# Strassen's seven products on the first four K chunks of eight gate/up passes, in a transformer layer on one core

## Chip, core, metric

One core of a Trainium2 chip runs the whole layer as one program. The metric is the device time of one execution in microseconds (us). Engines are named as in the profile: PE (TensorE matmuls), PEld (its weight loads), ACT (ScalarE), DVE (VectorE), POOL (GpSimd) and SP (SyncE, which here only issues DMAs).

## What is computed

A layer of width 2048 on 256 tokens: a SwiGLU feed-forward block, an attention block, a second feed-forward block, a gated embedding. The part that matters here is the feed-forward block, which runs twice:

```
def swiglu(x, w_gate, w_up, w_down):
    return (jax.nn.silu(x @ w_gate) * (x @ w_up)) @ w_down

f = swiglu(rmsnorm(h, g_ffn1_pre[i]), w_ffn1_gate[i], w_ffn1_up[i], w_ffn1_down[i])
h = h + 0.5 * rmsnorm(f, g_ffn1_post[i])
```

`w_gate` and `w_up` are 2048 x 5632, `w_down` is 5632 x 2048, all float32.

## The kernel before

**Products in three parts.** Every float32 operand is split into a rounded part (`high`) and the difference (`rest`), both in the matmul type fp32r. A product of two 128-row chunks is three matmuls into the same bank, 128x128 by 128x512: high by high, high by rest, rest by high (lines 679 to 681 in `products`, 663 to 665 in `group_product`).

**Passes and slots.** A feed-forward stage has `FB` = 11 passes `i`. A pass makes 512 columns of the hidden layer: first the gate block (8 slots), then the up block (8 slots). A slot is two K chunks of the weight (128 x 2 x 512 floats, 512 KB). The tokens are two tiles of 128, so a slot is 2 tiles x 2 chunks x 3 = 12 matmuls, and a pass is 192. The gate block accumulates in one pair of banks (`even`), the up block in the other (`odd`). Pass 0 is written out, passes 1 to 10 are a loop on every engine (`ffn` of each engine's part; lines 449, 1279 and 1723 are the loops of SP, ACT and DVE).

**The path of a weight slot.** SP issues its load into one of `RING` = 4 places of `raw` (line 430), as soon as the slot four before has been split. ACT casts it to `w_high` (line 1162) once PE is done with the slot four before. DVE subtracts and writes `w_rest` (line 1551). PE waits for that (`w_rest_done`). So every engine takes the slots in the one order that is written in the program, and SP's queue, ACT and DVE each do one thing after another.

**What else a pass does.** When PE ends a pass, DVE multiplies the two halves (`gate_up`, line 1685) and writes the product of pass `i` as 32x32 transposed blocks (`squares_of`, line 1694). Then SP moves the blocks to their places with 16 small DMAs from SBUF to SBUF (`move_hidden`, line 442; 32 KB each). They stand in SP's queue between the gate slots and the up slots of the next pass, behind a wait for `squares_ready`:

```
with sp.Fori(1, FB) as i:
    load_block(n0 + 2 * KS * i, wg, KS, NB * i)
    move_hidden(i, f)
    load_block(n0 + KS + 2 * KS * i, wu, KS, NB * i)
```

ACT and DVE split the moved blocks into `h_high` and `h_rest` later in that pass (lines 1267, 1702).

**Strassen's form exists already** in the down projection (`down`, `PAIR_ORDER`): for a group of four K chunks and two column blocks it makes seven products of half the height instead of eight. Four use sums of parts of the activations, and the weight operands of some are sums of weight blocks that DVE adds (lines 1570 to 1575). The seven partial sums are put together by DVE in the banks (`fix_odd`, lines 1769 to 1774, and `fix_even`, 1780 and 1781).

Of the kernel before, what the change touches and what calls it, by code (L numbers as in the profile page):

```python
# [16 lines left out]
F32 = mybir.dt.float32  # L17
F32R = mybir.dt.float32r
# [20 lines left out]
def layer_program(nc, x, p, g_ffn1_pre, w_ffn1_gate, w_ffn1_up, w_ffn1_down, g_ffn1_post,  # L39
# [34 lines left out]
    def group(i, inner):  # L74

        own = [(kind, None, i) for kind in ("b11", "sum1", "b22", "sum3", "sum2", "b21", "sum4")]
        return inner[0:1] + own[0:1] + inner[1:2] + own[1:3] + inner[2:3] + own[3:6] + inner[3:4] + own[6:]

    G0 = 2 * GROUPS
    PAIR_ORDER = (plains(0, G0, G0 + 5) + group(0, plains(0, G0 + 5, G0 + 9)) + group(1, plains(1, G0, G0 + 4))  # L80
# [24 lines left out]

    S_DOWN1 = S_FFN1 + 2 * KS * FB
# [4 lines left out]
    S_DOWN2 = S_FFN2 + 2 * KS * FB  # L111
    S_PROJ = S_DOWN2 + PAIR_OPS * (NBD // 2)
# [90 lines left out]
    def lag(n):  # L203

        return LAG * ((n >= S_QKV) + (n >= S_PROJ))

# [22 lines left out]
    with ExitStack() as ctx:  # L229
# [12 lines left out]
        def sem(name):  # L242
            return ctx.enter_context(nc.semaphore(name))
# [50 lines left out]
        turns_to = where[0]  # L294
        assert turns_to <= nc.sbuf_usable_end
        where[0] = turns_from
        z = sb("z", [P, T, ZW])
# [95 lines left out]
        chain_landed = [sem("chain_landed0"), sem("chain_landed1")]  # L393
        sum_ready = sem("sum_ready")
        combined, comb_high, comb_rest = sem("combined"), sem("comb_high"), sem("comb_rest")
        first_copied, fixed_odd, fixed_even = sem("first_copied"), sem("fixed_odd"), sem("fixed_even")
# [27 lines left out]
        def _(sp):  # L424
# [21 lines left out]
            def ffn(n0, wg, wu, f, s0=0):  # L446
                load_block(n0, wg, KS, 0, s0=s0)
                load_block(n0 + KS, wu, KS, 0)
                with sp.Fori(1, FB) as i:
                    load_block(n0 + 2 * KS * i, wg, KS, NB * i)  # L450
                    move_hidden(i, f)
                    load_block(n0 + KS + 2 * KS * i, wu, KS, NB * i)

# [195 lines left out]
        def _(pe):  # L649
            def group_product(n, kind, i, o, first, last):  # L650

                pe.wait_ge(w_rest_done, n + 1)
                wh, wr = w_high[:, n % RING], w_rest[:, n % RING]
                for c in range(CPS):
                    if kind in MIXED_AT:
                        m, at = MIXED_AT[kind], slice(c * P, (c + 1) * P)
                        xh, xr = x_high[:, CB * i + m, at], x_rest[:, CB * i + m, at]
                    else:

                        chunk, at = CB * i + c + (0 if kind == "b11" else CPS), slice(P if kind == "sum4" else 0,  # L660
                                                                                      S if kind == "sum4" else P)
                        xh, xr = h_high[:, chunk, at], h_rest[:, chunk, at]
# [230 lines left out]
            def ffn(n0, b0, u_x, u_h, f):  # L893
# [12 lines left out]
                if not f:  # L906
                    turn_gains()
                with pe.Fori(1, FB) as i:
                    n = n0 + 2 * KS * i
                    pe.wait_ge(silu_ready, f * FB + i)  # L910
# [236 lines left out]
        def _(act):  # L1147
# [16 lines left out]
            def high_down(n0, f, j, t):  # L1164
# [4 lines left out]
                if kind in RING_KINDS:  # L1169
                    at, k = ring_item(j, t)  # L1170
                    act.wait_ge(w_landed[k], 4 * (n0 - LAG * f + at) - 4 * k + 16)
                    src = raw[:, k]
# [75 lines left out]

            def ffn(n0, b0, u_h, job, f, between=None):
                def silu(i):  # L1250
                    act.wait_ge(w_used, n0 + KS + 2 * KS * i)
                    for t in range(T):
# [17 lines left out]

                late = LAG * f
                ahead(n0, KS - RING, RING - 1)
                act.wait_ge(rstd_ready, factors_up_to(job))
                silu(0)
                for m in range(KS + 1):
                    ahead(n0, KS - 1 + m, 1)
                    if between and m < 6:
                        between(m)
                with act.Fori(1, FB) as i:
                    n = n0 + 2 * KS * i  # L1280
                    ahead(n, 0, KS - 1, late=late)
# [255 lines left out]
        def _(dve):  # L1537
# [141 lines left out]

            def ffn(n0, b0, u_h, job, f):  # L1680
                def gate_up(i):
                    dve.wait_ge(w_used, n0 + 2 * KS + 2 * KS * i)
                    dve.wait_ge(silu_ready, f * FB + 1 + i)
# [31 lines left out]

                ahead(n0, KS - RING, KS + RING - 1)
# [5 lines left out]
                ahead(n0, 2 * KS - 1, 1)  # L1722
                with dve.Fori(1, FB) as i:
                    n = n0 + 2 * KS * i
                    squares_of(i)
# [440 lines left out]
```

## Time and profile before

| what | us |
|---|---|
| median of 3 runs (lowest to highest) | 1882.97 (1881.42 to 1884.64) |
| the profiled execution, its own time | 1885.05 |
| its span, first to last instruction | 1883.3 |
| PE busy in that span, 8562 matmuls | 1862.1 |
| DVE busy | 1251.0 |
| ACT busy | 943.0 |
| mean granted clock of TensorE | 0.999 |

A busy PE in the profile only says that some matmul was in flight: matmuls overlap, and the time from one start to the next is what counts. "Idle before" is idle time of an engine in front of an instruction, with what ended it. SP's instructions are listed as SPq: the time that its queue takes to issue.

### The profile page before, as it was taken

The page shows a single profiled execution, that of the slowest core. Times are in us where ns is not written, and L with a number is a line of the kernel's source. Part 1 is how long each engine was busy: PE and PEld are TensorE (multiplying, and loading weights), DVE is VectorE, ACT ScalarE, POOL GpSimd, SP SyncE. Part 2 cuts the span into 40 slices and gives each one's busy share as a digit, 9 for nine tenths or more (in the row PEclk, how much of TensorE's full clock was granted, in tenths as well). Part 3 has the DMA queues.
Part 4 walks back from the last instruction along what each step waited for, and adds up shares of the span by engine and source line. Part 5 has one row for each costly group of instructions (what it writes and reads, how often), then busy time and mean ns, then how long its engine had stood idle before and what let it go on. Part 6 is the DMA issues. An engine that isn't in the chain of part 4 may idle for free.

```text
span 1883.3 us, 24348 instructions
## 1 busy us (share of the span) xinstructions
PE 1862.1 (99%) x8562; PEld 1531.2 (81%) x8562; DVE 1251.0 (66%) x1400; ACT 943.0 (50%) x1239; POOL 114.0 (6%) x162
## 2 busy tenths in 40 slices
PE   9999999999999999999999999999999999999998
PEld 7888888888778877888888888888888877788886
DVE  5555555455698788777896755555555559968765
ACT  6444444444455556555565644444444445555663
POOL 1000000000000001012651100000000000000010
PEclk9999999999999999999999999999999999999999
DMA  7666666666566555655556566666666666565654
GB/s 258 202 203 207 203 194 193 199 220 210 178 212 215 196 196 177 198 170 164 154 182 201 164 211 208 203 203 207 202 203 193 193 217 206 186 220 200 207 190 145
DMA packets 214116, 371.55 MB, mean 197 GB/s; under 512 B 16592, under 2 KB 41632, under 8 KB 213664
## 3 DMA queue, kind: packets, MB, share of 16 engines
q1 hardware_dynamic: 213040, 367.20, 61.4%
q10 hardware_dynamic: 1008, 3.46, 0.5%
q8 instruction: 41, 0.67, 0.1%
q14 instruction: 27, 0.22, 0.0%
HBM read 358.01 MB, written 2.10 MB: 191 GB/s over the span
## 4 chain that ended last, share of the span: by engine, by line
PE 89%; DVE 8%; DMA 3%; ACT 0%; issue 0%; POOL 0%; SPq 0%; DVEq 0%; POOLq 0%; ACTq 0%
PE bank L679 27%; PE bank L681 26%; PE bank L680 26%; DVE w_rest L1564 4%; DMA branch<-in_w_ffn_down 2%; PE bank L665 1%; PE bank L664 1%; PE bank L663 1%; PE bank L1019 1%; DMA raw<-in_w_ffn_down 1%; PE bank L785 1%; PE bank L1048 1%; PE bank L1030 1%; DVE branch L1572 0%; DVE x_rest L1759 0%; DVE branch L1570 0%
## 5 line engine op out<-in xcount | busy, mean ns | idle before, releaser
L1551 DVE TENSOR_TENSOR w_rest<-raw,w_high 128x1024 fp32r<-128x1024 f32 x486 | 596.0, 1229 | 465.9 <-ACT w_high L1162 462.7
L1162 ACT CAST w_high<-raw 128x1024 fp32r<-128x1024 f32 x486 | 509.4, 1051 | 635.0 <-PE bank L681 494.0
L679 PE MATMUL bank<-w_high,x_high 128*128 128x512 f32 (+1 forms) x1912 | 745.9, 390 | 0.7 <-DVE x_rest L1990 0.2
L681 PE MATMUL bank<-w_high,x_rest 128*128 128x512 f32 (+1 forms) x1912 | 741.1, 388 | 0.0
L680 PE MATMUL bank<-w_rest,x_high 128*128 128x512 f32 (+1 forms) x1912 | 740.6, 387 | 0.0
L679 PEld LDWEIGHTS bank<-w_high,x_high 128*128 128x128 f32 x1912 | 359.1, 188 | 74.6 <-issue 2.1
L681 PEld LDWEIGHTS bank<-w_high,x_rest 128*128 128x128 f32 x1912 | 359.0, 188 | 74.2
L680 PEld LDWEIGHTS bank<-w_rest,x_high 128*128 128x128 f32 x1912 | 359.2, 188 | 71.7
L1180 ACT CAST w_high<-raw 128x1024 fp32r<-128x1024 f32 x136 | 142.0, 1050 | 121.1 <-PE bank L681 99.1
L1564 DVE TENSOR_TENSOR w_rest<-raw,w_high 128x1024 fp32r<-128x1024 f32 x136 | 165.3, 1221 | 37.6 <-ACT w_high L1180 35.9
L679 PE MATMUL bank<-w_high,h_high 128*128 128x512 f32 x448 | 176.5, 394 | 9.8 <-DVE w_rest L1564 9.8
L681 PE MATMUL bank<-w_high,h_rest 128*128 128x512 f32 x448 | 174.6, 390 | 0.0
L680 PE MATMUL bank<-w_rest,h_high 128*128 128x512 f32 x448 | 174.5, 389 | 0.0
L1180 ACT CAST w_high<-branch 128x1024 fp32r<-128x1024 f32 x72 | 75.8, 1053 | 76.7 <-DVE branch L1570 25.5
L679 PEld LDWEIGHTS bank<-w_high,h_high 128*128 128x128 f32 x448 | 84.1, 188 | 34.0 <-issue 15.0
L681 PEld LDWEIGHTS bank<-w_high,h_rest 128*128 128x128 f32 x448 | 84.1, 188 | 17.8
L590 POOL TENSOR_SCALAR msq<-stat 128x1 f32<-128x1 f32 x20 | 6.4, 318 | 1523.3 <-ACT junk L1191 1518.3
L680 PEld LDWEIGHTS bank<-w_rest,h_high 128*128 128x128 f32 x448 | 84.1, 188 | 16.8
L1564 DVE TENSOR_TENSOR w_rest<-branch,w_high 128x1024 fp32r<-128x1024 f32 x72 | 86.8, 1221 | 7.3 <-ACT w_high L1180 6.0
L663 PE MATMUL bank<-w_high,x_high 128*128 128x512 f32 x128 | 49.8, 389 | 0.0
L664 PE MATMUL bank<-w_rest,x_high 128*128 128x512 f32 x128 | 49.8, 389 | 0.0
L665 PE MATMUL bank<-w_high,x_rest 128*128 128x512 f32 x128 | 49.8, 389 | 0.0
(214 smaller groups left out, 1297.9 us busy)
## 6 DMA issues: line engine op xcount, KB each, us to landing
raw<-in_w_ffn_up SPq DMA_DIRECT2D x176, 512.0 KB, 4.5
raw<-in_w_ffn_gate SPq DMA_DIRECT2D x174, 512.0 KB, 4.4
raw<-in_w_ffn_down SPq DMA_DIRECT2D x144, 512.0 KB, 4.5
raw<-in_w_qkv SPq DMA_DIRECT2D x68, 512.0 KB, 3.9
raw<-in_w_o SPq DMA_DIRECT2D x32, 512.0 KB, 4.3
raw<-in_w_ple_gate SPq DMA_DIRECT2D x32, 512.0 KB, 4.0
branch<-in_w_ffn_down SPq DMA_DIRECT2D x30, 512.0 KB, 5.5
branch<-branch SPq DMA_DIRECT2D x320, 32.0 KB, 1.9
```

The lines of the kernel that those rows point to most:

```text
L663: nc.tensor.matmul(o[:], xh, wh[:, c, :], start=first and c == 0, stop=False)
L664: nc.tensor.matmul(o[:], xh, wr[:, c, :], start=False, stop=False)
L665: ins = nc.tensor.matmul(o[:], xr, wh[:, c, :], start=False, stop=last and c == CPS - 1)
L679: nc.tensor.matmul(o[:, 0:width], xh, wh, start=first and c == 0, stop=False, skip_group_check=go_on)
L680: nc.tensor.matmul(o[:, 0:width], xh, wr, start=False, stop=False, skip_group_check=go_on)
L681: ins = nc.tensor.matmul(o[:, 0:width], xr, wh, start=False, stop=last and c == chunks - 1, skip_group_check=go_on)
L785: ins = nc.tensor.transpose(b[:, (c * T + t) * P:(c * T + t + 1) * P], src(t, c), ident[:])
L1019: ins = nc.tensor.matmul(head_bank[h][:, at:at + keys], (q_rest if n == 2 else q_high)[:, q0:q0 + P], (k_rest if n == 1 else k_high)[:, 0: ...
L1162: nc.scalar.copy(slot(n, k)[0], raw[:, k]).then_inc(w_high_done, 1)
L1180: nc.scalar.copy(w_high[:, n % RING], src).then_inc(w_high_done, 1)
L1551: nc.vector.tensor_tensor(to_rest, raw[:, k], to_high.bitcast(F32), ALU.subtract).then_inc(w_rest_done, 1)
L1564: nc.vector.tensor_tensor(w_rest[:, n % RING], src, w_high[:, n % RING].bitcast(F32), ALU.subtract).then_inc(w_rest_done, 1)
```

## The change

Passes 1 to 8 (`MIX_FROM` = 1 to before `MIX_TO` = 9) of both feed-forward stages get a new order of work. The first four K chunks (two slots of the gate block, two of the up block) are no longer four slots of 12 matmuls but Strassen's seven operations of 6 matmuls, with the gate block and the up block as the two column blocks. The other slots stay ("plain"). A pass is then 19 operations, in the order that `MIX_ORDER` gives: plain gate slots 2 and 3, plain up slot 2, `b11`, plain up slot 3, `sum1`, `b22`, plain gate slot 4, `sum3`, `sum2`, `b21`, plain gate slot 5, `sum4`, plain gate slots 6 and 7, plain up slots 4 to 7.

- The four sums of parts of `x` are made once for each stage (`combine`, `combine_rest`, in pass 0) and kept in `mix_high`, `mix_rest`.
- Two weight blocks (gate slot 0, up slot 0) are loaded into `mix_chain` outside the ring of four. DVE turns them into the sums, with four additions in a pass.
- DVE combines the products with six operations on the banks (`fix_odd`) and two (`fix_even`), as in `down`.
- Passes 1 to 8 are written out instead of looped; passes 9 and 10 stay a loop.
- The 16 moves stand in SP's queue ahead of the load of plain gate slot 4.

```diff
+    MIX_FROM, MIX_TO = 1, FB - 2
+    MIX_ORDER = (plains(0, 2, 4) + plains(1, 2, 3) + [("b11", None, 0)] + plains(1, 3, 4)
+                 + [(kind, None, 0) for kind in ("sum1", "b22")] + plains(0, 4, 5)
+                 + [(kind, None, 0) for kind in ("sum3", "sum2", "b21")] + plains(0, 5, 6) + [("sum4", None, 0)]
+                 + plains(0, 6, KS) + plains(1, 4, KS))
...
             def ffn(n0, wg, wu, f, s0=0):
                 load_block(n0, wg, KS, 0, s0=s0)
                 load_block(n0 + KS, wu, KS, 0)
-                with sp.Fori(1, FB) as i:
-                    load_block(n0 + 2 * KS * i, wg, KS, NB * i)
...
+                for q in FFN_RING[2 * KS:]:
+                    kind, which, s, i = FFN_OPS[q]
...
+                    if q == ffn_at(i) + MIX_PLACE["plain", 0, 4]:
+                        move_hidden(i, f)
+                    r = FFN_RING_AT[q]
+                    before = FFN_RING[r - RING]
+                    if FFN_OPS[before][0] == "plain":
+                        sp.wait_ge(w_rest_done, n0 + before + 1)
...
+                    sp.dma_start(raw[:, r % RING], src).then_inc(w_landed[r % RING], 16)
...
+                for q in range(2 * KS, len(FFN_OPS)):
+                    kind, which, s, i = FFN_OPS[q]
...
+                    if kind == "plain":
+                        pe.wait_ge(w_rest_done, n0 + q + 1)
...
+                    else:
+                        own = kind in ("b11", "sum1", "sum2", "sum3")
+                        group_product(n0 + q, kind, 0, target[kind], own, own or kind == "b22",
+                                      x_high, x_rest, mix_high, mix_rest)
...
+                def rest_mix(q):
...
+                    dve.wait_ge(w_high_done, n + 1)
+                    nc.vector.tensor_tensor(w_rest[:, n % RING], src, w_high[:, n % RING].bitcast(F32), ALU.subtract
+                                            ).then_inc(w_rest_done, 1)
+                    if kind == "b11":
+                        dve.wait_ge(mix_landed[1], 16 * (groups + 1))
+                        nc.vector.tensor_tensor(turns, turns, other, ALU.add).then_inc(mix_sum_ready, 1)
...
+                for q in range(2 * KS, len(FFN_OPS)):
+                    i = FFN_OPS[q][3]
+                    t = q - ffn_at(i)
+                    if t == 0:
+                        squares_of(i)
+                    if t == MIX_T_EVEN:
+                        fix_even(i)
+                    if t == MIX_OPS - 1:
+                        gate_up(i)
+                    rest_mix(q + RING)
+                    if t == MIX_T_ODD:
+                        fix_odd(i)
+                    if t == MIX_T_MOVED:
+                        rest_moved(i)
```

What this does to the order, at the two places that the prediction speaks of.

SP's queue, the loop body of a pass of the kernel before, from the last two gate slots on (`branch<-branch` are the moves):

```order
L430 DMA raw<-in_w_ffn_gate 128x2x512
L428 REGISTER_ALU
L430 ISA [waits w_rest_done]
L430 DMA raw<-in_w_ffn_gate 128x2x512
L442 DMA branch<-branch 32x2x128 [waits squares_ready]
L442 DMA branch<-branch 32x2x128 x15
L428 REGISTER_ALU
L430 DMA raw<-in_w_ffn_up 128x2x512 [waits w_rest_done]
```

and SP's queue of one of the new passes, from its first load on:

```order
L522 DMA raw<-in_w_ffn_gate 128x2x512 [waits w_rest_done] x2
L522 DMA raw<-in_w_ffn_up 128x2x512 [waits w_rest_done] x3
L483 DMA branch<-branch 32x2x128 [waits squares_ready]
L483 DMA branch<-branch 32x2x128 x15
L522 DMA raw<-in_w_ffn_gate 128x2x512 [waits w_rest_done] x3
L522 DMA raw<-in_w_ffn_gate 128x2x512 [waits mix_sum_ready]
L522 DMA raw<-in_w_ffn_gate 128x2x512 [waits w_rest_done]
```

Before, eight loads of a pass stood ahead of the moves; now five do (gate slots 2 and 3, up slots 2 and 3, `b22`), and the first behind them is gate slot 4.

DVE around the end of a pass, in the loop of the kernel before (the transposes are the head of the loop body, the products of the halves its foot; here the foot, then the head):

```order
L1685 SCALAR_TENSOR_TENSOR branch<-bank,rstd,branch 128x512 [waits silu_ready]
L1685 SCALAR_TENSOR_TENSOR branch<-bank,rstd,branch 128x512
L1549 REGISTER_ALU
L1551 TENSOR_TENSOR w_rest<-raw,w_high 128x1024 [waits w_high_done]
...
L1694 STREAM_TRANSPOSE branch<-branch 128x512 [waits hidden_ready]
L1694 STREAM_TRANSPOSE branch<-branch 128x512
```

and between two of the new passes:

```order
L1840 SCALAR_TENSOR_TENSOR branch<-bank,rstd,branch 128x512 [waits silu_ready,w_used]
L1840 SCALAR_TENSOR_TENSOR branch<-bank,rstd,branch 128x512
L1884 TENSOR_TENSOR w_rest<-mix_chain_70,w_high 128x1024 [waits w_high_done]
L1888 TENSOR_TENSOR mix_chain_70<-mix_chain_70,mix_chain_71 128x1024 [waits mix_landed1]
L1849 STREAM_TRANSPOSE branch<-branch 128x512 [waits hidden_ready]
L1849 STREAM_TRANSPOSE branch<-branch 128x512
```

One addition of 128x1024 now stands ahead of the transposes on which the moves wait.

## Rows read from the trace of the kernel before

**Rows 1.** The page: busy time, the granted clock in slices, the chain that ended last.
```profile
PE 1862.1 (99%) x8562; PEld 1531.2 (81%) x8562; DVE 1251.0 (66%) x1400; ACT 943.0 (50%) x1239; POOL 114.0 (6%) x162
PEclk9999999999999999999999999999999999999999
PE 89%; DVE 8%; DMA 3%; ACT 0%; issue 0%; POOL 0%; SPq 0%; DVEq 0%; POOLq 0%; ACTq 0%
```

**Rows 2.** Busy time by engine in two passes: us, PE, PEld, DVE, ACT, POOL, clock, DMA.
```profile
98.00:141.52 43.52, 43.52 (x193) 36.04 (x192) 23.24 (x22) 18.84 (x19) 0.00 (x0) 1.00 0.64 205
141.52:185.04 43.52, 43.52 (x193) 36.04 (x192) 23.24 (x22) 18.81 (x19) 0.00 (x0) 1.00 0.65 205
```

**Rows 3.** PE in order of time, ends of two blocks: start us, us, instruction.
```profile
98.23 0.39 PE L679 MATMUL bank<-w_high,x_high 128*128 128x512 f32 x1
...
119.99 0.39 PE L679 MATMUL bank<-w_high,x_high 128*128 128x512 f32 x1
```

**Rows 4.** SP's queue in order of time, in the pass that begins at 98.23.
```profile
98.23 3.36 SPq L430 DMA_DIRECT2D raw<-in_w_ffn_gate  x2
102.30 10.23 SPq L442 DMA_DIRECT2D branch<-branch  x16
112.85 7.83 SPq L430 DMA_DIRECT2D raw<-in_w_ffn_up  x6
```

**Rows 5.** ACT in order of time, same pass.
```profile
109.36 1.05 ACT L1162 CAST w_high<-raw 128x1024 fp32r<-128x1024 f32 x1 [1.72 <-PE bank L681]
116.69 1.05 ACT L1162 CAST w_high<-raw 128x1024 fp32r<-128x1024 f32 x1 [6.28 <-DMA raw<-in_w_ffn_up]
```

**Rows 6.** DVE in order of time, same pass.
```profile
98.52 1.41 DVE L1685 SCALAR_TENSOR_TENSOR branch<-bank,rstd,branch 128x512 f32<-128x512 f32 x2 [0.45 <-PE bank L681]
99.84 1.22 DVE L1551 TENSOR_TENSOR w_rest<-raw,w_high 128x1024 fp32r<-128x1024 f32 x1
100.97 1.30 DVE L1694 STREAM_TRANSPOSE branch<-branch 128x512 f32<-128x512 f32 x2
...
117.78 3.75 DVE L1551 TENSOR_TENSOR w_rest<-raw,w_high 128x1024 fp32r<-128x1024 f32 x3 [6.11 <-ACT w_high L1162]
```

**Rows 7.** All 320 moves and all loads of L430: issue ns min/median/max; us from issue to landing.
```profile
L442 SPq DMA_DIRECT2D branch<-branch x320: 585/597/750, 58.4 to 1506.0; - x160
...
DMA to landing us min/median/max: 1.8/1.9/2.8
...
DMA to landing us min/median/max: 3.5/4.4/7.4
```

**Rows 8.** What PE waited for in all, by line: us, times, longest.
```profile
PE bank L679 <- DVE w_rest L1564: 9.8, 12, 1.3
```

**Rows 9.** DVE in the down projection: a weight split, six operations on the banks, a split.
```profile
593.31 1.23 DVE L1564 TENSOR_TENSOR w_rest<-raw,w_high 128x1024 fp32r<-128x1024 f32 x1 [1.49 <-ACT w_high L1180]
594.45 0.68 DVE L1769 TENSOR_TENSOR branch<-bank,branch 128x512 f32<-128x512 f32 x1
...
598.42 1.22 DVE L1564 TENSOR_TENSOR w_rest<-raw,w_high 128x1024 fp32r<-128x1024 f32 x1
```

**Rows 10.** Busy time by engine, 10 us of the first half of a down projection.
```profile
530.00:540.00 10.00, 8.95 (x40) 7.12 (x39) 10.00 (x10) 6.00 (x6) 0.00 (x0) 1.00 0.37 128
```

**Rows 11.** The last matmul of the span, and the granted clock behind it.
```profile
1874.28 0.39 PE L681 MATMUL bank<-w_high,x_rest 128*128 128x512 f32 x1
...
1874.80:1877.60 2.80, 0.00 (x0) 0.00 (x0) 1.95 (x3) 1.31 (x3) 0.51 (x2) 1.00 0.78 300
1877.70:1880.00 2.30, 0.00 (x0) 0.00 (x0) 2.06 (x4) 0.00 (x0) 0.14 (x1) 0.50 0.20 77
```

**Rows 12.** PE's first microseconds, in order of time.
```profile
1.52 2.93 PE L831 MATMUL bank<-ident 128*128 128x128 f32 x12 [1.52 <-POOL ident L576]
...
6.43 1.05 PE L841 MATMUL bank<-w_high,x_high 128*128 128x512 f32 x2
7.31 0.63 PE L841 MATMUL bank<-w_rest,x_high 128*128 128x512 f32 x2
7.78 0.40 PE L841 MATMUL bank<-w_high,x_rest 128*128 128x512 f32 x1
```

More of the change, by code:

```diff
@@ L448, in ffn, with part, chain_load @@
                 load_block(n0 + KS, wu, KS, 0)
-                with sp.Fori(1, FB) as i:
-                    load_block(n0 + 2 * KS * i, wg, KS, NB * i)
+                def part(w, i, s):
+                    return rows(w)[:, CPS * s:CPS * s + CPS, NB * i:NB * (i + 1)]
+                def chain_load(i, b):
+                    if i > MIX_FROM:
+                        sp.wait_ge(w_rest_done, n0 + ffn_at(i - 1) + MIX_PLACE["sum3" if b else "sum4"] + 1)
+                    else:
+                        sp.wait_ge(mix_rest_ready, f + 1)
+                    sp.dma_start(mix_chain[b][:], part(wu if b else wg, i, 0)).then_inc(mix_landed[b], 16)
+                for q in FFN_RING[2 * KS:]:
+                    kind, which, s, i = FFN_OPS[q]
+                    for b, end in ((0, "sum4"), (1, "sum3")):
+                        for j in range(MIX_FROM, MIX_TO):
+                            if q == (ring_after(ffn_at(j - 1) + MIX_PLACE[end]) if j > MIX_FROM else FFN_RING[2 * KS]):
+                                chain_load(j, b)
+                    if q == ffn_at(i) + MIX_PLACE["plain", 0, 4]:
[4 more added lines that the diff above has]
+                        sp.wait_ge(w_rest_done, n0 + before + 1)
+                    else:
+                        sums = 4 * (f * (MIX_TO - MIX_FROM) + FFN_OPS[before][3] - MIX_FROM)
+                        sp.wait_ge(mix_sum_ready, sums + MIX_SUM_AT["sum2" if FFN_OPS[before][0] == "b22" else "sum4"])
+                    if kind == "plain":
+                        src = part(wu if which else wg, i, s)
+                    else:
+                        src = part(wu if kind == "b22" else wg, i, 1)
+                    sp.dma_start(raw[:, r % RING], src).then_inc(w_landed[r % RING], 16)
+                n1 = n0 + len(FFN_OPS) - 2 * KS * MIX_TO
+                with sp.Fori(MIX_TO, FB) as i:
+                    load_block(n1 + 2 * KS * i, wg, KS, NB * i)
                     move_hidden(i, f)
-                    load_block(n0 + KS + 2 * KS * i, wu, KS, NB * i)
+                    load_block(n1 + KS + 2 * KS * i, wu, KS, NB * i)
             def down(n0, w, gain, f):
@@ L649, in _, with group_product @@
         def _(pe):
[L650 removed]
+            def group_product(n, kind, i, o, first, last, high=h_high, rest=h_rest, mh=x_high, mr=x_rest):
                 pe.wait_ge(w_rest_done, n + 1)
@@ L907, in ffn @@
                     turn_gains()
-                with pe.Fori(1, FB) as i:
-                    n = n0 + 2 * KS * i
+                target = {"b11": P_FIRST, "b22": odd[0], "b21": even[0], "sum4": even[1],
+                          "sum1": P_SUM1, "sum2": P_SUM2, "sum3": P_SUM3}
+                for q in range(2 * KS, len(FFN_OPS)):
+                    kind, which, s, i = FFN_OPS[q]
+                    t = q - ffn_at(i)
+                    done = f * (MIX_TO - MIX_FROM) + i - MIX_FROM
+                    if t == 0:
+                        pe.wait_ge(silu_ready, f * FB + i)
+                    if t == MIX_PLACE["plain", 1, 2]:
+                        pe.wait_ge(hidden_ready, f * FB + i)
+                    if kind == "b11" and i == MIX_FROM:
+                        pe.wait_ge(turn_rest, u_x + XU)
+                        if not f:
+                            pe.wait_ge(gain_T_ready, 2)
+                    elif kind == "b11":
+                        pe.wait_ge(mix_even_fixed, done)
+                    if kind == "sum1" and i == MIX_FROM:
+                        pe.wait_ge(mix_rest_ready, f + 1)
+                    if t == MIX_PLACE["plain", 1, 4]:
+                        pe.wait_ge(mix_odd_fixed, done + 1)
+                    if kind == "plain":
+                        pe.wait_ge(w_rest_done, n0 + q + 1)
+                        pair = odd if which else even
+                        for tile in range(T):
+                            ins = products(n0 + q, tile, (n0 + q) % RING, x_high, x_rest, CPS * s, pair[tile], s == 2,
+                                           s == KS - 1 or (which == 1 and tile == 1 and s == 3),
+                                           go_on=which == 1 and s >= 4)
+                        ins.then_inc(w_used, 1)
+                    else:
+                        own = kind in ("b11", "sum1", "sum2", "sum3")
+                        group_product(n0 + q, kind, 0, target[kind], own, own or kind == "b22",
+                                      x_high, x_rest, mix_high, mix_rest)
+                n1 = n0 + len(FFN_OPS) - 2 * KS * MIX_TO
+                with pe.Fori(MIX_TO, FB) as i:
+                    n = n1 + 2 * KS * i
                     pe.wait_ge(silu_ready, f * FB + i)
@@ new lines, in fix_even @@
+                def fix_even(i):
+                    dve.wait_ge(w_used, n0 + ffn_at(i) + MIX_T_EVEN + 1)
+                    nc.vector.tensor_tensor(even[0][:], even[0][:], mix_first, ALU.add)
+                    nc.vector.tensor_tensor(even[1][:], even[1][:], mix_left, ALU.subtract).then_inc(mix_even_fixed, 1)
+                ahead(n0, KS - RING, RING)
+                combine()
+                for q in range(KS, 2 * KS - 1):
+                    rest_mix(q + RING)
+                    if q == KS + 1:
+                        combine_rest()
```

147 lines of the change are left out of this document (131 added, 16 removed).

## The prediction

> **What bounds the kernel now.** I read the page first [rows 1]: PE is busy for 99% of the span at full clock, 89% of the chain that ended last is PE. In a stretch of such a kernel the number of matmuls counts, as long as nobody makes PE wait. Then two passes [rows 2]: each takes 43.52 us for 192 matmuls, so a matmul costs 43.52 / 192 = 0.2267 us from start to start, a slot of 12 takes 2.72, and DVE (23.24) and ACT (18.84) have half of the pass to spare. What PE waited for in all is 9.8 us, nearly all on DVE in the down projections [rows 8]. So fewer matmuls should pay in full, and the question is only whether they get their operands in time. For that I followed one pass through the queues [rows 3 to 6], and this is what the reader is to see there. All times from here on count from the pass's first matmul, at 98.23:
>
> - +0.29 DVE multiplies the halves of the old pass, then splits one weight slot, then transposes; SP starts the 16 moves at +4.07 and has issued the last at +14.30. They cost 10.23 / 16 = 0.64 us each in SP's queue, and it is the issue that costs, since each has landed 1.9 us after its issue began [rows 7].
> - In these 10 us SP issues no weights. The first load behind the moves goes out at +14.62, ACT casts it at +18.46, DVE has split it at 117.78 + 1.23 (its 3.75 for three, spaced 1.26) = 119.01, that is +20.78.
> - PE has slots 0 to 7 in hand until then, 8 x 2.72 = 21.76, and starts slot 8 at 119.99, +21.76. The cover is 0.98 us. PE shows no wait here, but the moves are hidden with one microsecond to spare, 20 times in the program.
>
> **The change, part by part.**
>
> *Matmuls.* Four slots of 12 become seven operations of 6: 48 - 42 = 6 fewer in a pass, 6 x 0.2267 = 1.36 us. For 2 x 8 = 16 passes that is 96 matmuls, 21.8 us. A pass of nothing but matmuls takes 186 x 0.2267 = 42.16.
>
> *DVE.* 19 splits instead of 16 and 4 additions, 7 x 1.14 (a split of this size starts 1.14 after the one before, 594.45 - 593.31, [rows 9]) = 8.0; six operations on the banks 598.42 - 594.45 = 3.97 [rows 9], two more by the same rate 1.3. With the 23.24 of before that is 36.5 us in a pass of 42.16 or more. It fits, though no longer with much room; ACT gets 3 casts of 1.05 and a small copy more, 18.84 + 3.8 = 22.6, which hides. The sums of `x` are made in pass 0, where half of DVE is free, once in a stage: nothing on the path. 14 loads through the ring and two outside it are 16 blocks of 512 KB, as before. Written-out code costs nothing either: the down projections are written out already, and PE waits there for DVE alone [rows 8].
>
> *The moves.* This is the term that decides. Their wait and their 16 issues now stand behind five loads of the pass instead of eight. What PE can do without a load from behind them is gate slots 2 and 3, up slots 2 and 3 (4 x 2.72) and `b11`, `sum1`, `b22` (3 x 1.36): 14.96 us, where it was 21.76. The work ahead of the load is no shorter. DVE has one addition more ahead of the transposes, +1.14; the written-out queue saves the gap of 0.32 between the last move and the load (112.53 to 112.85, [rows 4]), of which I take 0.2. So gate slot 4 is split at 20.78 + 1.14 - 0.2 = +21.7 and PE, which wants it at +14.96, stands still for **6.8 us in each of the 16 passes**. Behind it the other three loads follow at once, as in [rows 6], and PE goes on with 27.2 us of work. The pass takes 14.96 + 6.8 + 27.2 = 48.9, which is 43.5 + 5.4. Bounds: the first load lands between 3.5 and 4.4 us after its issue [rows 7] where it took 3.84, so the loss is 5.4 with -0.4 and +0.6. Sum: 16 x 5.4 = **86 us slower**, of which the saving of 21.8 is already taken off.
>
> *Behind the stall.* The thinnest place is the split of gate slot 7: after the stall DVE makes seven splits and one addition (9.1 us), then the six operations (3.97), then this split, from +20.6 on: done at about +34.8, and PE wants it at +35.4. It fits by half a microsecond. The new waits have more: PE needs the six operations for up slot 4 at +38.1, they are done at +33.7; the two for the gate banks and ACT's silu behind them take 2.6 us while PE has four up slots, 10.9. In the first half of a down projection, where DVE is 100% busy, PE waits up to 1.3 us for a group [rows 8, 10]; this bounds what it could cost here: 0 to 1.3 a pass, 0 to 21 us in all. I take 0, since outside that stretch DVE has 6 us of room.
>
> *The clock.* PE has no stall of this length in the trace of before, its longest wait is 1.3 [rows 8]. One place shows what a long one does: the last matmul starts at 1874.28, at 1877.60 the granted clock is still at its upper level, 2.4 GHz, and from 1877.70 it is at half, 1.2 GHz [rows 11]. That was some 3 us after PE's work had ended, and 6.8 is more than twice that. So I expect the clock to fall in every stall. What it costs until it is back: at the start of the program two 128x512 matmuls take 0.44 each (6.43 to 7.31), from 7.31 on 0.235 [rows 12], so half level it is, and PE's first matmul was at 1.52, 5.7 us before. At half level the work of t us takes 2t. The bounds are 0 (the clock does not fall) and 5.7 / 2 = 2.85 us lost a stall; I take 2.2, nearer to the start of the program, where PE also had small pauses. 16 x 2.2 = 35 us.
>
> The Trainium skill, TensorE: Matmul & The Clock Gate, section HAM oscillation — how this bites in real kernels, tells of a kernel whose PE waits for a DMA in every K tile, falls back to half rate in each wait and pays anew at each tile. The trace of before has only the one fall at its end; by the page the term of 35 us stands, by waits that the trace shows within the program it would be 0.
>
> **Sum.** 1883 + 86 + 35 = 2004. The profiled execution took 1885.05, its span 1883.3, the median of the runs is 1882.97, 0.1% lower; I start from the median, as the terms are differences.
>
> **Rivals.**
>
> *The clock stays.* The stall comes as worked out, PE resumes at full rate: 1883 + 86 = 1969. For it: the trace has no fall within the program. Against it: the fall at its end [rows 11].
>
> *The moves don't hold the load: faster.* The place is the same, the first load behind the moves. The point from which it decides: from the moves' start (+5.2) to a split slot 4 there are 14.96 - 5.2 = 9.8 us, of which load, cast and split take 6.2 (20.78 - 14.62), so 16 issues must be done in 3.6, 0.22 each. Then a pass takes 42.16 and the program 1883 - 22 = 1861. Against it: not one of 320 issues took under 0.585 [rows 7]. The Trainium skill, DMA: Bandwidth & Descriptors, section Issuing engines are not separate DMA queues, says that the time to initiate a DMA is usually small beside the DMA itself. By that rule this rival would win; the row has 0.64 to issue against 1.9 to land, with 16 in a row, and I go by the row.
>
> *DVE takes back the gain.* The moves are hidden, but DVE makes PE wait up to 1.3 us in each pass, as in the down projections: 1861 + 21 = 1882, no change. Against it: the half of a microsecond above, and it needs the moves hidden too. Together with the stall it adds up to 21 to 2004.
>
> *The change does less than it says.* The order of PE's instructions has 6 matmuls fewer in a pass, so the saving itself is there.
>
> **Chances.** Stall and falling clock 0.62, stall at full clock 0.26, faster 0.08, no change 0.02, worse than all this 0.02. Runs of before lie within 0.1% of their median, so about 0.2% can be told from no change. Faster 0.08, same 0.02, slower 0.90. The range goes from the second case with its lower bound (1969 - 6, and some room for moves that are issued a little faster, 16 x 0.6 = 10: 1953) to the first with the clock's upper bound, the load's and half of DVE's (1883 + 96 + 46 + 5 = 2030).
>
> **What would show it.** In the changed kernel's trace: PE idle 16 times in front of a gate slot, put down to DVE's split, about 6.8 us each and 109 us in all; ACT idle before that cast with the DMA as releaser, 9 to 10 us; SP's 16 moves 10.2 us long, followed at once by a load; a mixed pass of 49 to 51 us; passes 9 and 10 at 43.5 as before; the granted clock at half level for some microseconds behind each stall. Wrong I am if SP's moves start earlier than 5 us into the pass or are issued faster, if PE's wait is under 3 us, or if the clock shows full in those passes (then the second case).

## The result: 7.2% slower, by stalls where the prediction had them

The changed kernel takes 2018.34 us (median of 4 runs, 2017.0 to 2020.3), the kernel before 1883.81 beside it (1881.42 to 1885.5): ratio 1.0716, 95% interval 1.0702 to 1.0731. The prediction was 2004, range 1953 to 2030, slower.

The page of the changed kernel, the same lines as [rows 1]:

```profile
span 2015.5 us, 22976 instructions
PE 1876.5 (93%) x8466; PEld 1532.8 (76%) x8466; DVE 1458.0 (72%) x1652; ACT 996.6 (49%) x1305; POOL 114.3 (6%) x162
PEclk9899999999999999999999989999999999999999
PE 67%; DVE 14%; SPq 8%; DMA 8%; ACT 2%; issue 1%; POOL 0%; ACTq 0%; DVEq 0%; POOLq 0%
```

PE has 96 matmuls fewer, and yet more busy time, since it ran some of them slowly: two digits of the clock show an 8 where every one was a 9. On the chain that ended last PE falls from 89% to 67%, and SP's queue, which had 0%, has 8%. The waits say where (engine, line, what was waited for: us in total, times, longest):

```profile
ACT w_high L1403 <- DMA raw<-in_w_ffn_gate: 184.0, 20, 12.1
...
PE bank L754 <- DVE w_rest L1884: 116.0, 17, 8.8
...
PE bank L754 <- DVE w_rest L1713: 10.3, 14, 1.1
```

The last row is the old wait of the down projections, 9.8 in [rows 8]. The 116.0 are new. Where each of the two comes from is read in one pass, the one that begins at 161.89. First SP's queue (start us, us, instruction):

```profile
115.33 11.12 SPq L483 DMA_DIRECT2D branch<-branch  x16
126.50 6.79 SPq L522 DMA_DIRECT2D raw<-in_w_ffn_gate  x5
...
167.01 10.19 SPq L483 DMA_DIRECT2D branch<-branch  x16
177.25 6.67 SPq L522 DMA_DIRECT2D raw<-in_w_ffn_gate  x5
```

The moves start 5.12 us into the pass, are issued in 10.19, and the first load behind them goes out at +15.36. ACT, ahead of the cast of that load, then DVE, ahead of its split (in brackets: idle time before it, and what ended it):

```profile
170.31 1.05 ACT L1403 CAST w_high<-raw 128x1024 fp32r<-128x1024 f32 x1 [1.67 <-PE bank L756]
181.22 1.04 ACT L1403 CAST w_high<-raw 128x1024 fp32r<-128x1024 f32 x1 [9.87 <-DMA raw<-in_w_ffn_gate]
```

```profile
173.67 1.22 DVE L1891 TENSOR_TENSOR mix_chain<-mix_chain,raw 128x1024 f32<-128x1024 f32 x1
182.30 1.23 DVE L1884 TENSOR_TENSOR w_rest<-raw,w_high 128x1024 fp32r<-128x1024 f32 x1 [7.42 <-ACT w_high L1403]
```

And PE, from the last matmul ahead of gate slot 4 on, and at the end of the first pass of the block:

```profile
56.81 0.47 PE L754 MATMUL bank<-w_high,x_high 128*128 128x512 f32 x1 [1.74 <-DVE w_rest L1884]
...
176.63 0.39 PE L740 MATMUL bank<-w_high,mix_rest 128*128 128x512 f32 x1
183.58 0.80 PE L754 MATMUL bank<-w_high,x_high 128*128 128x512 f32 x1 [6.57 <-DVE w_rest L1884]
184.18 0.63 PE L755 MATMUL bank<-w_rest,x_high 128*128 128x512 f32 x1
184.60 0.63 PE L756 MATMUL bank<-w_high,x_rest 128*128 128x512 f32 x1
...
187.59 0.43 PE L754 MATMUL bank<-w_high,x_high 128*128 128x512 f32 x1
```

The page puts the wait down to DVE. But DVE itself was idle for 7.42 us ahead of this split, ACT for 9.87 ahead of the cast, and the load came late because SP was busy with the moves. The engine that a wait names is only the last link: walk back until one link is not idle.

Busy time by engine in stretches (us, PE, PEld, DVE, ACT, POOL, granted clock, DMA share, GB/s): a new pass, three pieces of it, and an old-style pass behind the eight new ones.

```profile
161.90:213.10 51.20, 44.63 (x189) 36.44 (x188) 35.78 (x37) 22.17 (x24) 0.00 (x0) 0.93 0.55 175
176.90:180.70 3.80, 0.12 (x1) 0.00 (x0) 0.00 (x0) 0.00 (x0) 0.00 (x0) 1.00 0.59 171
180.90:187.60 6.70, 4.02 (x10) 3.15 (x11) 5.30 (x5) 3.88 (x4) 0.00 (x0) 0.50 0.97 338
187.70:190.00 2.30, 2.30 (x12) 1.87 (x11) 0.71 (x2) 1.42 (x2) 0.00 (x0) 1.00 0.55 117
445.00:488.52 43.52, 43.52 (x194) 36.01 (x193) 27.94 (x30) 19.93 (x21) 0.00 (x0) 1.00 0.60 181
```

In the first 3.8 us of the stall no engine of the core does any work, and the DMA engines are busy for 0.59 of the time. Four microseconds into the stall the clock goes to its lower level (0.50, 1.2 GHz), and it stays there until 187.65, some four microseconds behind PE's return at 183.58. In these four microseconds matmuls start 0.43 us apart instead of 0.2267. The passes behind the new ones take 43.52, as in [rows 2].

**Where 132.2 us of span come from** (2015.5 - 1883.3), counted from matmul start to matmul start:

| term | us |
|---|---|
| 16 stalls at gate slot 4, 6.65 to 9.01, mean 7.30 | +116.9 |
| half rate behind them, 3.1 to 4.4 us of it each, half of that lost, mean loss 1.88 | +30.0 |
| the first matmul after each, 0.60 to the next instead of 0.43 (183.58 to 184.18) | +2.7 |
| a wait between passes 0 and 1 (54.8, until 56.81), and half rate behind it | +1.8 +1.7 |
| 96 matmuls fewer | -21.8 |
| last matmul to the end of the span: 9.67 instead of 8.98 | +0.7 |
| sum | 132.0 |

### The profile page after: what moved, and what is told of

Same layout as the page of the kernel before. It is cut to its first block, busy times and chain, and to the rows that moved or that the text cites. A ratio compares the mean times of both kernels' runs of the same rounds, so it can differ in the third digit from the quotient of the medians.

```text
span 2015.5 us, 22976 instructions
## 1 busy us (share of the span) xinstructions
PE 1876.5 (93%) x8466; PEld 1532.8 (76%) x8466; DVE 1458.0 (72%) x1652; ACT 996.6 (49%) x1305; POOL 114.3 (6%) x162
## 4 chain that ended last, share of the span: by engine, by line
PE 67%; DVE 14%; SPq 8%; DMA 8%; ACT 2%; issue 1%; POOL 0%; ACTq 0%; DVEq 0%; POOLq 0%
PE bank L754 19%; PE bank L755 19%; PE bank L756 18%; SPq L483 8%; DVE w_rest L1713 4%; DMA raw<-in_w_ffn_gate 3%; DMA branch<-in_w_ffn_down 3%; PE bank L738 3%; PE bank L740 3%; PE bank L739 3%; DVE w_rest L1884 2%; DVE branch L1840 1%; DVE branch L1849 1%; ACT w_high L1403 1%; DVE mix_chain L1888 1%
## 5 line engine op out<-in xcount | busy, mean ns | idle before, releaser
L754 PE MATMUL bank<-w_high,x_high 128*128 128x512 f32 (+1 forms) x1656 | 661.5, 399 | 116.9 <-DVE w_rest L1884 116.0
L755 PE MATMUL bank<-w_rest,x_high 128*128 128x512 f32 (+1 forms) x1656 | 652.3, 394 | 0.0
L756 PE MATMUL bank<-w_high,x_rest 128*128 128x512 f32 (+1 forms) x1656 | 651.8, 394 | 0.0
L754 PEld LDWEIGHTS bank<-w_high,x_high 128*128 128x128 f32 x1656 | 318.9, 193 | 190.3 <-DVE w_rest L1884 121.1
L1884 DVE TENSOR_TENSOR w_rest<-raw,w_high 128x1024 fp32r<-128x1024 f32 x224 | 270.4, 1219 | 235.4 <-ACT w_high L1403 233.9
L1403 ACT CAST w_high<-raw 128x1024 fp32r<-128x1024 f32 x224 | 235.3, 1051 | 408.5 <-DMA raw<-in_w_ffn_gate 184.0
L1700 DVE TENSOR_TENSOR w_rest<-raw,w_high 128x1024 fp32r<-128x1024 f32 x230 | 283.4, 1239 | 143.0 <-ACT w_high L1270 141.6
L756 PEld LDWEIGHTS bank<-w_high,x_rest 128*128 128x128 f32 x1656 | 317.7, 192 | 67.2
L755 PEld LDWEIGHTS bank<-w_rest,x_high 128*128 128x128 f32 x1656 | 318.9, 193 | 63.3
L1270 ACT CAST w_high<-raw 128x1024 fp32r<-128x1024 f32 x230 | 239.8, 1051 | 226.3 <-PE bank L756 195.9
L1288 ACT CAST w_high<-raw 128x1024 fp32r<-128x1024 f32 x136 | 141.8, 1051 | 119.7 <-PE bank L756 96.5
L1713 DVE TENSOR_TENSOR w_rest<-raw,w_high 128x1024 fp32r<-128x1024 f32 x136 | 165.2, 1220 | 35.5 <-ACT w_high L1288 33.9
L1403 ACT CAST w_high<-mix_chain 128x1024 fp32r<-128x1024 f32 x80 | 82.4, 1048 | 50.3 <-PE bank L756 48.5
L1884 DVE TENSOR_TENSOR w_rest<-mix_chain,w_high 128x1024 fp32r<-128x1024 f32 x80 | 96.3, 1220 | 11.5 <-ACT w_high L1403 11.5
```

The source lines that it names most:

```text
L754: nc.tensor.matmul(o[:, 0:width], xh, wh, start=first and c == 0, stop=False, skip_group_check=go_on)
L755: nc.tensor.matmul(o[:, 0:width], xh, wr, start=False, stop=False, skip_group_check=go_on)
L756: ins = nc.tensor.matmul(o[:, 0:width], xr, wh, start=False, stop=last and c == chunks - 1, skip_group_check=go_on)
L1270: nc.scalar.copy(slot(n, k)[0], raw[:, k]).then_inc(w_high_done, 1)
L1288: nc.scalar.copy(w_high[:, n % RING], src).then_inc(w_high_done, 1)
L1403: nc.scalar.copy(w_high[:, n % RING], src).then_inc(w_high_done, 1)
```

## Experiments

Two theories share the loss. **Q**: the moves in SP's queue hold the load of gate slot 4. **C**: each stall also costs a stretch at half clock. Against them stood **D** (DVE, which has 36 us of work in a pass, is late by itself) and **L** (the loads or the DMA engines are slow). The first four ran beside a kernel before of 1883.48, the others beside 1883.09.

**The moves three loads further back** (`moves_late`): again eight loads of a pass stand ahead of them. By the prediction's durations PE has 6 x 2.72 + 7 x 1.36 = 25.8 us in hand until the first load behind them is wanted, where the way to it takes some 21.7.

```diff
-                    if q == ffn_at(i) + MIX_PLACE["plain", 0, 4]:
+                    if q == ffn_at(i) + MIX_PLACE["plain", 0, 6]:
                         move_hidden(i, f)
```

> The changed kernel with one edit: the 16 moves stand in SP's queue ahead of the load of gate slot 6 instead of gate slot 4. Theory Q (SP's queue: the moves hold back the load of gate slot 4): the 16 waits of about 7 us go, and with them the half clock behind them; a mixed pass takes 42.2 us, where it takes 51.2 now; 2018 - 16 x 9.0 = 1874, and not over 1880. Rival D (DVE: its 36.5 us of work in a pass, in one order, is what PE waits for): the splits, additions and fixes are all still there, so the wait stays or only changes its place: 2000 to 2018. Rival L (the load itself is late, because 16 blocks and 16 moves share the DMA engines): the same bytes in the same pass, 2010 or more.

Measured: 1878.83 (1876.34 to 1881.12, 7 runs), ratio 0.9973 (0.9961 to 0.9984). One line undoes the whole loss and leaves the kernel 0.3% faster than before. SP's queue in a pass, then what PE waited for, then a stretch one pass long:

```profile
107.72 10.59 SPq L483 DMA_DIRECT2D branch<-branch  x16
118.36 1.10 SPq L522 DMA_DIRECT2D raw<-in_w_ffn_gate  x2
```

```profile
PE bank L754 <- DVE w_rest L1713: 9.3, 12, 1.1
...
PE bank L754 <- DVE w_rest L1884: 6.9, 8, 2.0
```

```profile
105.66:148.20 42.54, 42.42 (x187) 34.80 (x186) 35.56 (x37) 22.50 (x23) 0.00 (x0) 1.00 0.65 211
```

The moves cost the same 10 us in the queue, with as many loads, casts and splits; only what stands behind them has changed. So it is Q, and neither D nor L. The room is smaller than the 25.8 - 21.7 of above: with more loads ahead of them the moves begin at +6.6 in this pass (which begins at 101.09), and gate slot 6 is split at +23.7. Of the 116.0 us of waits 6.9 are left: one behind pass 0, as in the change, at gate slot 7 one of 1.1 and one of 2.2 in pass 1 of the two blocks, and five of 0.4 to 1.1, each in a pass whose moves took 10.8 us or more.

**The transposes earlier** (`turn_first`): the moves stay, but DVE transposes ahead of its split of `b11` and the first addition, so that the moves can start some 2 us sooner.

```diff
+                squares_of(MIX_FROM)
                 rest_mix(2 * KS - 1 + RING)
...
-                    if t == 0:
-                        squares_of(i)
...
                     if t == MIX_OPS - 1:
                         gate_up(i)
+                        if i + 1 < MIX_TO:
+                            squares_of(i + 1)
```

> The changed kernel with DVE's transposes ahead of the split of b11 and of the first addition, instead of behind them; SP's queue is as it was. Theory Q: the moves start 2 x 1.14 = 2.3 us earlier in the pass, so each of the 16 waits is 2.3 us shorter, 6.9 becomes 4.6; if the clock still falls in each, 2018 - 36 = 1982; if it falls no longer, 1952. Rival D: DVE does the same work in the same pass, 2018. Rival L: 2018.

Measured: 1989.29 (1987.99 to 1990.04), ratio 1.056 (1.0542 to 1.0577).

```profile
161.02 10.19 SPq L483 DMA_DIRECT2D branch<-branch  x16
171.25 1.10 SPq L522 DMA_DIRECT2D raw<-in_w_ffn_gate  x2
```

In the pass of these rows, which begins at 158.04, the load goes out at +13.21 instead of +15.36, and the stall is 4.45 us where the changed kernel has 6.73. Over the 16 the mean is 5.31, 2.0 less, about what the moves start earlier (Q). That is 32 us. Half rate takes 8.5 of it back, since it costs more here and not less, 2.41 us a stall instead of 1.88; 2.7 come on top from pass 0, where the wait is 0.75 and no fall follows it. That makes 26 of the 29 that came out, 7 short of what I expected; the other 3 were not taken apart. The clock falls nearer to PE's return, in seven of the stalls for 3.41 us that lie wholly behind it, in the others for 6.83 or more.

**The clock held up** (`kept_warm`): ahead of PE's wait for gate slot 4, 28 matmuls whose product nobody reads.

```diff
+                    if t == MIX_PLACE["plain", 0, 4]:
+                        for _ in range(28):
+                            nc.tensor.matmul(P_SUM3[:], x_high[:, 0, 0:P], x_high[:, 0:CPS, :].rearrange("p c s -> p (c s)"),
+                                             start=True, stop=True)
```

> The changed kernel with 28 more matmuls of 128x512 in each mixed pass, on parts of x that are there, into a bank that the next product overwrites, put ahead of PE's wait for gate slot 4: 6.35 us of work inside the stall. Theory C (about 30 us of the loss are the half clock behind the stalls): PE does not pause for more than 1 us, the clock stays at its upper level, the load comes no earlier, so 2018 - 30 = 1988. Rival (the half clock costs nothing, since something else sets the end of the pass): 2018. Rival (the extra work is paid in full): 2018 + 16 x 6.35 = 2120.

Measured: 1991.97 (1991.0 to 1993.62), ratio 1.0578 (1.0561 to 1.0596). Windows of a pass with its stall, then behind it:

```profile
170.00:177.50 7.50, 7.50 (x35) 6.21 (x34) 0.00 (x0) 0.72 (x1) 0.00 (x0) 1.00 0.54 169
178.90:186.00 7.10, 6.86 (x30) 5.68 (x31) 7.08 (x7) 5.26 (x6) 0.00 (x0) 1.00 0.79 247
```

The time without useful work is about the same (16 gaps of 7.47 us, counted as the stalls in the table), DVE is as idle in it, but behind it the clock is at its upper level where the changed kernel had 0.50. Of the 26.4 us between 2018 and 1992, 2.4 don't belong to the stalls: the wait behind pass 0 is 1.1 here, and no fall follows it. The other 24.0 are the price of the clock, less what this run pays itself, against 30.0 + 2.7 by the table. Of the difference 2.7 us are the longer gaps, 16 x (7.47 - 7.30), 1.7 the one fall that remained, and 1.7 the first matmul behind each gap, 0.335 to the next instead of 0.2267; 2.6 were not taken apart.

**The old kernel with its moves at the same place** (`before_early`): no Strassen; the moves stand ahead of the sixth gate load of a pass instead of behind the eighth.

```diff
-                    load_block(n0 + 2 * KS * i, wg, KS, NB * i)
+                    load_block(n0 + 2 * KS * i, wg, 5, NB * i)
                     move_hidden(i, f)
+                    load_block(n0 + 2 * KS * i, wg, KS, NB * i, s0=5)
```

> The kernel before, without any of Strassen's form, with the 16 moves ahead of gate slot 5 instead of behind gate slot 7: PE has 5 x 2.72 = 13.6 us in hand until a load from behind the moves is needed, where the trace of before has it split at 20.8. Theory Q: PE waits 7.2 us in each of 20 passes and the clock falls as in the changed kernel, about 1.9 us each: 1884 + 20 x 9.1 = 2066; without a fall 2028. Rival D: DVE has half of each pass free here, so nothing changes: 1884. Rival L: the same bytes at the same pace, 1884.

Measured: 2072.11 (2070.62 to 2073.3), ratio 1.1001 (1.0983 to 1.102).

```profile
PE bank L680 <- DVE w_rest L1552: 141.0, 20, 7.3
```

20 stalls of 6.9 to 7.5 us, by the same arithmetic as in the prediction: 20.78 until the first load behind the moves is split, less 5 x 2.72 = 13.6 of cover, is 7.2. The loss does not need Strassen's form at all, and the kernel before was one microsecond from it. The clock falls in each of the 20, in every second one for 10.24 us instead of 6.83; half rate costs 2.19 us a stall. The time lies 6 us above what I expected.

**Half the moves on another queue** (`moves_halved`): of the 16 moves of a new pass eight stay with SP, ACT issues the other eight after its cast of `b22`. As many moves, as many bytes.

```diff
-                for g in range(G):
+                for g in range(G // 2 if isinstance(i, int) else G):
...
+                    if t == 2:
+                        act.wait_ge(squares_ready, f * MOVED + i)
+                        for g in range(G // 2, G):
+                            for r in range(G):
+                                act.dma_start(moved[g * SQ:(g + 1) * SQ, :, r, :],
+                                              squares_out[r * SQ:(r + 1) * SQ, :, g * P:(g + 1) * P]
+                                              ).then_inc(moved_landed, 16)
```

> Eight of a mixed pass's 16 moves stay on SP's queue where the change has them, the other eight are issued by ACT after its cast of b22. Theory Q (SP's queue holds the load of gate slot 4 behind the moves): eight moves cost SP 8 x 0.64 = 5.1 us less, so the wait at gate slot 4 falls from 6.7 to 9.0 us to some 1.6 to 3.9, the mean by 5.1 us. A pass loses about 5.1 us and most of the 1.9 us that the half clock costs: 16 x 5.1 to 16 x 7.0 less than the change's 2018, so 1906 to 1937, 1915 if the clock falls after some of the waits only. Rival M (the wait is for the bytes of the moves or for their landing, not for their issue): as many moves, as many bytes, so the wait stays at 6.7 us or more and the time within 10 us of 2018.

Measured: 1916.03 (1912.14 to 1916.86), ratio 1.0168 (1.0152 to 1.0183). SP's queue and what PE waited for:

```profile
152.22 5.06 SPq L483 DMA_DIRECT2D branch<-branch  x8
157.33 7.10 SPq L522 DMA_DIRECT2D raw<-in_w_ffn_gate  x5
```

```profile
PE bank L754 <- DVE w_rest L1891: 37.7, 16, 4.3
```

So it is the time in the queue: with eight issues less in it a wait falls from (116.0 - 1.74) / 16 = 7.1 to 37.7 / 16 = 2.4 us, 4.7 less (5.1 expected), and 102 us of the 135 are gone. The clock falls behind four of the 16 waits, those of 3.1 us and more (start to start), and behind none of those of 1.7 to 2.8.

The Trainium skill, DMA: Bandwidth & Descriptors, section Issuing engines are not separate DMA queues, says that starting DMAs from several engines saves only the time on the sequencer, which is usually small beside the DMA. The first half is what this run shows; the second doesn't hold for 16 small moves in a row, 10.2 us of issue where one lands in 1.9.

**The first two loads into `mix_chain` later** (`late_chain`): `moves_late`, and these two, which wait for the sums of `x`, stand two ring loads further back.

```diff
-                            if q == (ring_after(ffn_at(j - 1) + MIX_PLACE[end]) if j > MIX_FROM else FFN_RING[2 * KS]):
+                            if q == (ring_after(ffn_at(j - 1) + MIX_PLACE[end]) if j > MIX_FROM else FFN_RING[2 * KS + 2]):
```

> moves_late, and the first two loads of the sums (mix_chain of the first mixed pass of each half) stand two ring loads later in SP's queue. Theory: what is left in moves_late of the change's stalls are one wait of 1.7 us after the first pass of FFN1 and one of 2.2 us in FFN2's, because these two loads hold SP until the sums are ready and the ring loads stand behind them; after each the clock is at half for 3.4 us, that is 1.7 us lost. Both go: 1.7 + 2.2 + 2 x 1.7 = 7.3 us less than moves_late's 1878.8, so 1871 to 1874. Rival: the wait is DVE's or ACT's own lateness behind the sums of pass 0; then it stays and the time is 1877 to 1881.

Measured: 1875.7 (1872.16 to 1878.66), ratio 0.996 (0.9947 to 0.9974). That is 2 us above what I expected, and the interval overlaps that of `moves_late`. The theory was half right. The wait behind pass 0 of the first block and the fall behind it are gone. But the 2.2 in the second block was not these loads' doing: it stands at gate slot 7 of pass 1, and it is now 0.85, while the same place in the first block has gone from 1.1 to 2.2. What happens there: ACT waits 3.3 us for the load of gate slot 6, the first behind the moves, DVE 3.1 for ACT, and then DVE's six operations on the banks stand ahead of the split of gate slot 7.

**DVE's room** (`dve_two_more`): `moves_late` with two more additions on DVE ahead of `fix_odd`.

```diff
+                    if t == MIX_T_ODD - 1:
+                        for _ in range(2):
+                            step(nc.vector.tensor_tensor(mix_parts[:].rearrange("p m c n -> p (m c n)"),
...
+                                                         ALU.add))
```

> moves_late with two more additions of 128x1024 on DVE in every mixed pass, ahead of fix_odd (their sums are never read). Theory: DVE has no room left between gate slots 4 and 7, so each addition, about 1.1 us, is paid in full there: 2.2 us x 16 = 35 us over moves_late's 1878.8, so 1905 to 1920, more if the clock falls in these waits (1.7 us each, up to 27 us more). Rival D0 (as the prediction took it, with half a microsecond of margin at gate slot 7 and room elsewhere): 1.7 us x 16 = 27 us over, 1900 to 1908. Rival R (the small waits left in moves_late are the ring's, and DVE has several us of room): 1877 to 1882.

Measured: 1902.52 (1900.4 to 1905.35), ratio 1.0098 (1.0082 to 1.0113), 23.7 more than `moves_late`. DVE, then PE at one of the waits:

```profile
122.77 2.48 DVE L1954 TENSOR_TENSOR mix_parts<-x_high,x_rest 128x1024 f32<-128x1024 f32 x2
125.28 1.23 DVE L1884 TENSOR_TENSOR w_rest<-raw,w_high 128x1024 fp32r<-128x1024 f32 x1
```

```profile
129.51 0.39 PE L756 MATMUL bank<-w_high,x_rest 128*128 128x512 f32 x1
131.66 0.50 PE L754 MATMUL bank<-w_high,x_high 128*128 128x512 f32 x1 [1.77 <-DVE w_rest L1884]
```

The additions take 125.28 - 122.77 = 2.5 us; PE waits 1.93 (start to start) in 14 of the 16 passes and 2.1 and 2.25 in the others. So 0.6 us were free there and the rest is paid in full. My theory of no room at all, 1905 and up, falls; the half microsecond of the prediction (rival D0) stands. Behind the 14 waits of 1.93 the clock did not fall.

**The reorderings together** (`late_best`): `late_chain` with the transposes of `turn_first`, and `fix_odd` behind the split of gate slot 7:

```diff
-                    if t == MIX_T_ODD:
+                    if t == MIX_T_ODD + 1:
                         fix_odd(i)
```

> late_chain, DVE's 32 transposes issued ahead of its split of b11 as in turn_first, and its correction of the odd product (fix_odd) behind the split of gate slot 7 instead of ahead of it. Theory: with the loads in time, DVE is what PE waits for next, 0.25 to 1.1 us at gate slots 6 and 7 of most mixed passes in moves_late; fix_odd behind the split takes these waits away, some 0.4 us x 16 = 6 us. So 1865 to 1870, against 1862 for no wait at all (before's time less 96 matmuls of 0.2267 us). Rival: the waits only move to the next split or to the bank that fix_odd frees, and the time is that of late_chain within 2 us; or the clock falls once in a pass at a new wait, 1.7 us each, and it is slower than late_chain by 10 us or more.

Measured: 1866.92 (1865.16 to 1869.67), ratio 0.9917 (0.9903 to 0.993): 0.8% faster than the kernel before, 7.5% than the change. SP's queue at two passes, what PE waited for, and a stretch one pass long:

```profile
105.90 10.55 SPq L483 DMA_DIRECT2D branch<-branch  x16
...
148.06 10.18 SPq L483 DMA_DIRECT2D branch<-branch  x16
```

```profile
PE bank L754 <- DVE w_rest L1713: 8.6, 12, 1.1
```

```profile
103.60:145.76 42.16, 42.16 (x188) 34.91 (x187) 35.71 (x37) 22.48 (x23) 0.00 (x0) 1.00 0.65 212
```

A pass is 148.06 - 105.90 = 42.16 us, the 186 matmuls of the prediction and nothing else. Apart from pass 1 of the first block (waits of 1.0 and 0.9), only the old waits of the down projections are left. The clock stays up within the program. Two edits separate this run from `late_chain`; what each of them gives was not measured.

## Why the prediction was right, and where its terms were off

*The saving.* 1.36 us a pass and 42.16 for a pass of nothing but matmuls: `late_best` shows this pass. In the change it is in the table, unseen behind the stalls.

*The moves.* This was the deciding term, and its steps hold: moves at +5.2 (5.12), 16 in 10.2 us (10.19), gate slot 4 split at +21.7 (21.64), wanted at +14.96, a stall of 6.8 (6.73). That is so in seven of the 16 passes, nearly every second one, with stalls of 6.65 to 6.96. In seven others the moves took 10.8 to 11.3, since single issues stand up to 1.74 us apart, and the stall was 7.25 to 7.93. The last two are the first new passes of the two blocks, 7.34 and 9.01 (below). So the mean is 7.30 and this term was 8 us too small. My bounds for the landing of the load behind the moves, 3.5 and 4.4, were the shortest and the median of [rows 7], whose longest is 7.4; that did no harm, since the 16 loads landed in 3.85 to 4.19.

What the slow seven have in common is a packet that the profile calls instruction, presumably the program's own code: the page counts 64 of them on q8 where the kernel before, with its passes in loops, has 41. The packets on the DMA queues (packets, MB, share) while the moves of a slow pass were issued, 115.3 to 126.5, and then of a fast one, 167.0 to 177.3:

```profile
q8 instruction: 1, 0.02, 0.7%
q14 instruction: 1, 0.01, 0.3%
...
q1 hardware_dynamic: 1138, 0.47, 17.2%
```

The fast one has the queue of the loads and moves alone. A q8 packet of 16 KB stands in this stretch in each of the seven slow passes, and in none of the seven fast ones; in each slow one the longest issue begins within half a microsecond of the packet. In the two kernels whose passes are loops, before and `before_early`, no issue of a move is over 750 ns, in the change the longest is 1699. No run tests this by itself, and how such a packet would make an issue of SP longer isn't shown.

*The clock.* Forecast to fall in every stall, it fell in all 16. The size, 2.2 a stall, was near: 1.88 of half rate and 0.17 for the first matmul behind it. `kept_warm` shows that this loss is real and the clock's own. It agrees with the Trainium skill, TensorE: Matmul & The Clock Gate, section HAM oscillation — how this bites in real kernels: a wait in each pass, and the price anew each time.

*What was costed at nothing.* I counted 16 blocks of 512 KB as before and put pass 0 down with nothing on the path. But the first two loads into `mix_chain` wait for the sums of `x` (line 500, in SP's queue) and hold the ring loads behind them: the 1.74 us ahead of 56.81, with half rate 3.5 in all. In the first new pass of either block DVE is still at the splits of these held loads until +2.4 and +2.3, so the moves begin at +7.4 and +7.2 there, and in the second block, where PE had not waited ahead of the pass, the stall is 9.01. I counted the loads and did not ask what the first of them waits for. Written-out code I put down at nothing as well, since PE waits for DVE alone in the down projections; by the rows above it is the likely reason for the slow issues of seven passes, whose stalls are 0.9 longer, 6 us of the 8.

*DVE.* In the change PE shows no wait at gate slot 7, where I had given DVE half a microsecond: in the pass above the split is done at 198.74 and PE starts the slot at 199.23. `dve_two_more` measured 0.6 there, with the moves further back. The bound of 1.3 a pass was not needed in the change.

*The sum.* 134.5 us slower beside the same runs, 121 forecast. The stalls give +8, the first pass +3.5, clock and first matmul -2.3, the tail +0.7, which makes 131; 2.3 of the rest is the distance of the two profiled executions from the medians. The rivals: *the clock stays* is refuted by the rows at 0.50, *the moves don't hold the load* by the queue, and *DVE takes back the gain* by `moves_late`, where all waits of that kind come to less than 7 us instead of 21.

## What to carry to other kernels

In a queue that works in order, compare the longest block of issues with the work that its readers have in hand when it begins; whoever makes that work shorter (here by 6.8 us) or moves loads from ahead of the block to behind it has to move the block too. Small DMAs cost by number: 16 issues of 0.64 us took 10 us of SP's queue in every pass, and the one line that put them three loads later was worth 139 us. The stalls here, of 6.65 to 9.01 us, cost some 2 us each beyond their length, because the clock fell in them; unused matmuls in the stall show how much that is.

## What I had not expected of the hardware

- A short pause may be followed by a fall of the clock, or not. After the pauses of 1.7 to 1.8 us behind pass 0 it fell (in the change and in `moves_late`, 3.41 us at half each), after 2.2 in `moves_late`, 2.14 and 2.25 in `dve_two_more` as well; after 2.24 in `late_chain`, 14 times 1.93 in `dve_two_more`, and 1.7 to 2.8 in `moves_halved` it did not. The length alone doesn't decide. What does is open.
- The eight moves from ACT's queue landed in 4.0 us at the median, those from SP in 1.9, in the same run (DMA issues of the page of `moves_halved`):

```profile
branch<-branch SPq DMA_DIRECT2D x192, 32.0 KB, 1.9
branch<-branch ACTq DMA_DIRECT2D x128, 32.0 KB, 4.0
```

SP's loads go out at the same time there, which may be the reason; this wasn't tried.
